# Expert layer of a decoder block: fp32 products on blocks of 64 tokens in two column halves, weights through a ring of 40 tiles

## The chip, the cores and the metric

The kernel runs on one core of a Trainium2 chip. Times are device microseconds of one execution. The engines are TensorE (PE in the profile, its weight loads PEld), VectorE (DVE), ScalarE (ACT), GpSimd (POOL) and SyncE (SP), which only issues DMAs. They run side by side and wait for one another through semaphores.

## What is computed

A decoder block for 1024 tokens of width 1024: adaLN modulation, a mixer with a pooling branch and a Mamba-2 branch, and then a mixture of experts. The change touches the last part, which is, cut to what matters:

```python
    weights = (gw * ew).reshape(-1)
    experts = (gsel * EXPERTS_PER_GROUP + ei).reshape(-1).astype(jnp.int32)
...
    def expert_block(args):
        xb, e = args
        a, g = jnp.split(xb @ w13[e], 2, axis=-1)
        return (jax.nn.silu(a) * g) @ w2[e]
...
    out = jnp.zeros((T, d), y.dtype).at[t_buf].add(y * w_buf[:, None].astype(y.dtype))
```

Each token has 2 of 32 experts; w13[e] is 1024x1024 and w2[e] 512x1024. The result, times the gate g2, is added to x, and a final RMSNorm follows. All is fp32. The number of tokens of each expert depends on the data. On the given inputs the reference's routing yields 21, 9, 14, 145, 62, 65, 112, 34, 117, 36, 69, 56, 37, 64, 27, 162, 71, 170, 38, 93, 29, 126, 61, 46, 35, 42, 60, 85, 72, 29, 40 and 21, together 2048. Rounded up expert by expert that is 35 blocks of 128 or 47 blocks of 64.

## The kernel before

The kernel runs its phases one after another, each in a block of its own with a barrier before it. The last, phase_experts, holds the routing, the experts and the final norm.

Routing (routing, line 1431) turns the logits into one-hot choices, counts the tokens of each expert, gives each expert whole blocks of BLOCK = 128 rows, and makes by matmul three things: a table of the expert of each block, tokens (for each row of each block the token number) and row_weight. SyncE, ScalarE, TensorE and VectorE read the number of blocks from the table (passes, line 1666) and loop over the blocks.

For each block, TensorE transposes the gathered rows (turn_x, line 1939), computes both halves of xb @ w13 over 8 weight tiles (up, line 1952), transposes the gated result of the block before (turn_s), and computes its product with the 4 tiles of w2 (down, line 1965). fp32 is made of fp32r products: each weight tile of 128x1024 is split by ScalarE into w_hi (hi, line 1806) and by VectorE into w_lo (lo, line 1876), x and s likewise, and product (line 99) issues three matmuls of 128x512 where one would do in exact arithmetic. So a tile costs TensorE six matmuls, and a block 72.

SyncE loads the weight tiles of a block into raw, 12 tiles, and skips a load where two neighbouring blocks have the same expert (pieces, line 1700). It can start only when the table is there. Split tiles lie in 6 slots.

POOL gathers the rows of a block from DRAM by an indirect DMA (gather_x, line 1761), four blocks ahead, multiplies a finished y by the gate g2 and adds it to x2 in DRAM by an indirect DMA that accumulates (start_y, line 1769). Before that, x_row and y_row, one column of tokens, are copied for the DMA. The next such DMA waits until the last has landed (finish_y), since two blocks may hold the same token. When all is added, SyncE reloads x2 and the final norm runs tile by tile.

Each line of the code below has the number that the profile gives. A matmul record of the profile carries the line of the helper product, 101 to 103, where it comes from there.

## Time and profile before

| | us |
|---|---|
| median of 3 runs | 2152.43 (2150.93 to 2153.84) |
| the profiled execution | 2153.84, its span 2152.1 |
| TensorE busy | 1979.1 (92%) |
| VectorE busy | 1422.2 (66%) |
| ScalarE busy | 973.3 (45%) |
| POOL busy | 575.3 (27%) |

The busy shares are means over the whole span. What the last stage does is read from windows of it; there the kernel's stages have different limits. A timeline row gives start, length, engine, line, operation, what is written and read, and in brackets how long the engine idled before and who released it. Matmul lengths contain the depth of the pipeline, so the distance of two starts is the time that one costs.

### The profile page before, as it was taken

The numbers are of one execution on the slowest core, as the hardware profiler recorded it, in microseconds if no ns is written. First come the engines' busy times: TensorE is split into PE (matmuls) and PEld (weight loads), VectorE is DVE, ScalarE is ACT, GpSimd is POOL, SyncE is SP. The second block draws the span as 40 slices with busy tenths as digits, with TensorE's granted clock in tenths as the row PEclk, the third lists the DMA queues.
The fourth block names the chain that finished last, engine by engine and source line by source line (L and its number), as shares of the span: only waits on it lengthen the run. The fifth ranks groups of instructions, "written<-read, shape, count | busy, mean of one in ns | idle before, by whom it ended". The sixth has DMA issues, their size and how long they took to land. (4 is left out here: it accounts for less than half of the span.)

```text
span 2152.1 us, 29576 instructions
## 1 busy us (share of the span) xinstructions
PE 1979.1 (92%) x9553; PEld 1573.4 (73%) x9553; DVE 1422.2 (66%) x1500; ACT 973.3 (45%) x1387; POOL 575.3 (27%) x412
## 2 busy tenths in 40 slices
PE   5789899989999998899999989959999999999992
PEld 3368778768877886687888868857777777777772
DVE  2656746674665567375222235459999999999994
ACT  2324412531341243134111122128888888888883
POOL 0012610540162045000000001023445453535431
PEclk9989999999999999999999999959999999999996
DMA  9732221312221222212222225347799977999994
GB/s 319 249 88 73 83 72 49 105 50 70 64 98 53 59 90 82 98 40 63 65 65 67 56 82 182 108 174 291 260 365 354 360 289 250 321 362 352 350 343 162
DMA packets 197938, 358.40 MB, mean 167 GB/s; under 512 B 18422, under 2 KB 126662, under 8 KB 197862
## 3 DMA queue, kind: packets, MB, share of 16 engines
q1 hardware_dynamic: 175046, 304.13, 40.1%
q0 software_dynamic: 13584, 29.04, 5.0%
q10 hardware_dynamic: 9234, 24.16, 3.4%
q8 instruction: 56, 0.92, 0.2%
q14 instruction: 18, 0.15, 0.0%
HBM read 341.25 MB, written 35.93 MB: 175 GB/s over the span
## 5 line engine op out<-in xcount | busy, mean ns | idle before, releaser
L1878 DVE TENSOR_TENSOR p_w_lo<-p_raw,p_w_hi 128x1024 fp32r<-128x1024 f32 x420 | 557.9, 1394 | 5.7 <-ACT p_w_hi L1811 4.9
L1811 ACT ACTIVATE p_w_hi<-p_raw 128x1024 fp32r<-128x1024 f32 x420 | 444.4, 1064 | 128.8 <-PE p_g L103 92.1
L101 PE MATMUL p_pair<-p_hT_hi,p_w_hi 128*128 128x512 f32 x1024 | 416.4, 407 | 18.0 <-POOL p_w_lo L592 14.2
L102 PE MATMUL p_pair<-p_hT_lo,p_w_hi 128*128 128x512 f32 x1024 | 401.2, 392 | 0.0
L103 PE MATMUL p_pair<-p_hT_hi,p_w_lo 128*128 128x512 f32 x1024 | 401.1, 392 | 0.0
L101 PEld LDWEIGHTS p_pair<-p_hT_hi,p_w_hi 128*128 128x128 f32 x1024 | 193.7, 189 | 66.1 <-issue 27.8
L102 PEld LDWEIGHTS p_pair<-p_hT_lo,p_w_hi 128*128 128x128 f32 x1024 | 193.9, 189 | 44.9 <-issue 6.7
L103 PEld LDWEIGHTS p_pair<-p_hT_hi,p_w_lo 128*128 128x128 f32 x1024 | 193.6, 189 | 41.4
L1771 POOL TENSOR_TENSOR p_yb<-p_yb,p_g 128x1024 f32<-128x1024 f32 x35 | 112.2, 3206 | 142.2 <-ACT p_yb L1831 142.2
L1109 DVE TENSOR_TENSOR p_w_lo<-p_raw,p_w_hi 128x1024 fp32r<-128x1024 f32 x36 | 44.1, 1225 | 153.8 <-ACT p_w_hi L1052 153.5
L101 PE MATMUL p_a<-p_w_hi,p_xT_hi 128*128 128x512 f32 x280 | 120.1, 429 | 14.4 <-DVE p_w_lo L1878 13.1
L101 PE MATMUL p_pair<-p_yh,p_w_hi 128*128 128x512 f32 x256 | 105.6, 413 | 26.5 <-DVE p_yl L817 26.5
L642 ACT ACTIVATE p_w_hi<-p_raw 128x1024 fp32r<-128x1024 f32 x56 | 59.4, 1060 | 147.6 <-PE p_pair L103 132.2
L101 PE MATMUL p_y<-p_w_hi,p_sT_hi 128*128 128x512 f32 x280 | 112.9, 403 | 4.4 <-DVE p_sT_lo L1897 4.4
L613 POOL TENSOR_TENSOR p_x_dec<-p_x_dt,p_gs 128x512 f32<-128x512 f32 x28 | 29.2, 1044 | 326.9 <-DVE p_x_dt L785 326.9
L1762 POOL COPY p_x_row<-p_tokens 128x1 uint32 (+1 forms) x35 | 69.2, 1979 | 167.4 <-PE p_x L1942 165.8
L102 PE MATMUL p_a<-p_w_lo,p_xT_hi 128*128 128x512 f32 x280 | 110.1, 393 | 0.0
L103 PE MATMUL p_a<-p_w_hi,p_xT_lo 128*128 128x512 f32 x280 | 110.0, 393 | 0.0
L101 PE MATMUL p_g<-p_w_hi,p_xT_hi 128*128 128x512 f32 x280 | 109.9, 392 | 0.0
L102 PE MATMUL p_y<-p_w_lo,p_sT_hi 128*128 128x512 f32 x280 | 109.8, 392 | 0.0
L103 PE MATMUL p_y<-p_w_hi,p_sT_lo 128*128 128x512 f32 x280 | 109.8, 392 | 0.0
L103 PE MATMUL p_g<-p_w_hi,p_xT_lo 128*128 128x512 f32 x280 | 109.7, 392 | 0.0
(351 smaller groups left out, 3746.2 us busy)
## 6 DMA issues: line engine op xcount, KB each, us to landing
p_raw<-in_w SPq DMA_DIRECT2D x384, 512.0 KB, 6.8
p_raw<-in_w_in SPq DMA_DIRECT2D x64, 512.0 KB, 4.1
p_ada<-in_ada_w SPq DMA_DIRECT2D x24, 1024.0 KB, 7.7
p_seg<-acs_rows ACTq DMA_DIRECT2D x32, 512.0 KB, 4.1
p_x<-in_x SPq DMA_DIRECT2D x16, 512.0 KB, 8.8
p_raw<-in_w_branch_ssd SPq DMA_DIRECT2D x16, 512.0 KB, 3.5
p_exp_l<-exp_rows ACTq DMA_DIRECT2D x56, 128.0 KB, 2.9
acc_ssd<-p_acc SPq DMA_DIRECT2D x8, 512.0 KB, 2.6
```

The lines of the kernel that those rows point to most:

```text
L101: pe.matmul(out, hi, rhs_hi, start=start, stop=False)
L102: pe.matmul(out, hi, rhs_lo, start=False, stop=False)
L103: return pe.matmul(out, lo, rhs_hi, start=False, stop=stop)
L613: pool.tensor_tensor(x_dec[:], x_dt[:], bc(gs[:, 2, c, :].unsqueeze(2), XG), ALU.mult).then_inc(xdec_made, 1)
L642: act.activation(w_hi[:, slot], raw[:, slot], ACT.Copy).then_inc(hi_made, 1)
L1109: dve.tensor_tensor(w_lo[:, slot], raw[:, slot], w_hi[:, slot].bitcast(F32), ALU.subtract).then_inc(lo_made, 1)
L1762: pool.tensor_copy(x_row[:], tokens[:, bass.ds(j, 1)]).then_inc(x_row_made, 1)
L1771: pool.tensor_tensor(yb[:], yb[:], g2[:], ALU.mult).then_inc(y_scaled, 1)
L1811: act.activation(w_hi[:, split_slot(i)], raw[:, slot], ACT.Copy).then_inc(hi_made, 1)
L1878: dve.tensor_tensor(w_lo[:, split_slot(i)], raw[:, raw_slot(i)], w_hi[:, split_slot(i)].bitcast(F32), ALU.subtract).then_inc(lo_made, 1)
```

## The change

The experts are computed in fp32 itself, without a split: hi, lo, x_hi, x_lo, s_hi, s_lo and product are gone from this phase. A block has 64 tokens. TensorE's stationary operand has 64 columns, and two matmuls go to the two column halves of the array (output partitions 0 to 63 and 64 to 127), each with its own 512 of the 1024 output columns. So xb holds 128 rows of 512: for row t and for row 64 + t the two halves of one token, and the DRAM tensors are addressed as 2048 half rows (halves). A job of TensorE is 24 matmul instructions: 8 tiles times 2 halves in up, 4 times 2 in down.

Every expert has at least one block, also if it had no token. The weights of all 32 experts are loaded once, in fixed order, through a ring of 40 tiles (12 tiles an expert), with addresses that don't depend on the table; SyncE starts at once and looks at the table only from tile 40 on, when it must wait for a slot. TensorE and VectorE run 32 loops, one for each expert, with bounds from the table; ScalarE and POOL have one loop. down() in a pass works on the job of the pass before, so VectorE copies the 4 tiles of w2 into a buffer w2 of their own in each job (w2_copy). ps_up, ps_s, ps_x and ps_y are one bank each, the scratch of routing lies where w2 and others lie later, and the final norm's tiles lie in the ring.

The diff, cut; of replaced lines only some are shown, since they are printed above:

```diff
-BLOCK = P
-MAX_BLOCKS = 2 * T // BLOCK + NE - 1
+BLOCK = 64
+MIN_JOBS = NE
+MAX_JOBS = (2 * T - NE) // BLOCK + NE
+NB = MAX_JOBS + 1
+KEEP_CLEAR = FF // P * D * 4
...
-        link(dve.tensor_copy(blocks_f[:], count_i[:]))
+        link(dve.tensor_scalar(blocks_f[:], count_i[:], 1.0, None, ALU.max))
...
+        dve.tensor_copy(kept.table[0:1, 0:NE + 1], ps_base[0:1, 0:NE + 1]).then_inc(table_made, 1)
+        dve.tensor_scalar(kept.table[0:1, NE + 1:NE + 2], ps_base[0:1, NE:NE + 1], -2.0, None, ALU.add).then_inc(table_made, 1)
...
-        dve.tensor_copy(tokens[:], token_f[:]).then_inc(tokens_made, 1)
+        dve.tensor_scalar(tokens[:], token_f[:], 2.0, half_no[:, 0:1], ALU.mult, ALU.add).then_inc(tokens_made, 1)
...
-        pe.matmul(ps_base[:, 0:NE], blocks_bf[:], kept.tri_strict[0:NE, 0:NE], start=True, stop=True)
-        pe.matmul(ps_base[0:NE, NE:NE + 1], kept.tri[0:NE, 0:NE], blocks_f[:], start=True, stop=True).then_inc(based, 1)
-        pe.wait_ge(past_made, 1)
-        pe.matmul(ps_cnt[0:1, 64:64 + MAX_BLOCKS + 1], kept.ones[0:NE, 0:1], past[:], start=True, stop=True)
-        pe.matmul(ps_cnt[0:1, 192:193], blocks_f[:], kept.ones[0:NE, 0:1], start=True, stop=True).then_inc(tabled, 1)
+        pe.matmul(ps_base[:, 0:NE + 1], blocks_bf[:], kept.tri_strict[0:NE, 0:NE + 1], start=True, stop=True).then_inc(based, 1)
...
+    NS = 40
+    ring = sb("ring", [P, NS, D])
+    ring_at = kept.end
+    xb = sb("xb", [P, HALF])
+    rows_at = sb.at
+    xT = sb("xT", [P, KT // 2, 2, BLOCK])
+    th = sb("th", [P, FF // 2])
+    s = sb("s", [P, FF // 2])
+    sT = sb("sT", [P, FT // 2, 2, BLOCK])
+    yw = sb("yw", [P, HALF])
+    yb = sb("yb", [P, HALF])
+    g2 = sb("g2", [P, HALF])
+    gf = sb("gf", [P, D])
...
+        w2 = sb("w2", [P, FT, D], at=scratch_at)
+        sb = Arena(nc, "p7", ring_at)
...
+        def jobs_before(eng, e):
+            return eng.value_load(kept.table[0:1, e:e + 1], min_val=e, max_val=MAX_JOBS - NE + e)
...
+        def slot(e, i):
+            return (e * NP + i) % NS
+        def landed(e, i):
+            return ((e * NP + i) // NS + 1) * 16
+        def halves(ap):
+            return ap.rearrange("t (h n) -> (t h) n", h=2)
...
+            sp.sem_inc(up_used, KT)
+            seen, jobs = -1, None
+            for e in range(NE):
+                for i in range(NP):
+                    old = e * NP + i - NS
+                    if old >= 0:
+                        old_e, old_i = old // NP, old % NP
+                        if seen < 0:
+                            sp.wait_ge(table_made, 1)
+                        if old_e != seen:
+                            seen, jobs = old_e, jobs_before(sp, old_e + 1)
+                        if old_i < KT:
+                            sp.wait_ge(up_used, jobs * KT + (old_i + 1))
+                        else:
+                            sp.wait_ge(w2_made, jobs * FT + (old_i - KT + 1))
+                    if i < KT:
+                        src = a["w13"][0, e, i * P:(i + 1) * P, :]
+                    else:
+                        src = a["w2"][0, e, (i - KT) * P:(i - KT + 1) * P, :]
+                    sp.dma_start(ring[:, slot(e, i)], src).then_inc(w_in[slot(e, i)], 16)
...
+            def add_y(j):
+                pool.tensor_copy(y_row[:], tokens[:, bass.ds(j, 1)]).then_inc(y_row_made, 1)
+                pool.wait_ge(y_read, j + 1 + CREDIT)
+                pool.tensor_tensor(yb[:], yw[:], g2[:], ALU.mult).then_inc(y_free, 1)
+                pool.wait_ge(y_row_made, j + 1 + CREDIT)
+                pool.wait_ge(y_free, j + 1 + CREDIT)
                 pool.sem_inc(y_row_seen, 1)
+                pool.indirect_dma_start(out=halves(dram["x2"]), in_=yb[:], in_offset=None, compute_op=ALU.add,
+                                        bounds_check=2 * T - 1, oob_is_err=False,
...
+            for j in range(1, 3):
+                pool.wait_ge(x_turned, j)
                 gather_x(j)
+            pool.wait_ge(x_turned, 3)
+            gather_x(3)
+            add_y(0)
+            with pool.Fori(2, m + 1) as j:
+                pool.wait_ge(x_turned, j + 2)
+                gather_x(j + 2)
+                pool.wait_ge(y_out, j * 16 - 16)
+                add_y(j - 1)
+            for k in range(2):
+                pool.wait_ge(y_out, m * 16 + 16 * k)
+                add_y(m + k)
+            pool.wait_ge(y_out, m * 16 + 32)
...
+            with act.Fori(1, n) as j:
+                gate(j)
+                x_keep(j + 1)
+                y_copy(j - 1)
+                s_keep(j)
+            y_copy(n - 1)
...
+            def w2_copy(j, e):
+                for k in range(FT):
+                    dve.wait_ge(w_in[slot(e, KT + k)], landed(e, KT + k))
+                    dve.wait_ge(down_used, j * FT + (k + 1))
+                    dve.tensor_copy(w2[:, k], ring[:, slot(e, KT + k)]).then_inc(w2_made, 1)
             row_weights_vector(dve)
+            dve.wait_ge(tokens_made, 1)
+            dve.memset(sT[:], 0.0).then_inc(s_kept, 1)
+            for k in range(FT):
+                dve.memset(w2[:, k], 0.0).then_inc(w2_made, 1)
+            before = 0
+            for e in range(NE):
+                after = jobs_before(dve, e + 1)
+                with dve.Fori(before, after) as j:
+                    gate(j)
+                    w2_copy(j, e)
+                before = after
...
+            def up(j, e):
+                pe.wait_ge(x_kept, j + 1)
                 for k in range(KT):
+                    pe.wait_ge(w_in[slot(e, k)], landed(e, k))
+                    w = ring[:, slot(e, k)].rearrange("p (m h n) -> p m h n", m=2, h=2)
+                    for h in range(2):
+                        mm = pe.matmul(ps_up[h * BLOCK:(h + 1) * BLOCK].rearrange("t (m n) -> t m n", m=2),
+                                       xT[:, k % 4, k // 4], w[:, :, h], start=(k == 0), stop=(k == KT - 1))
+                    mm.then_inc(up_used, 1)
+            def down(last):
+                pe.wait_ge(s_kept, last + 1)
+                pe.wait_ge(y_read, last + (CREDIT - 1))
                 for k in range(FT):
+                    pe.wait_ge(w2_made, last * FT + (k + 1))
+                    for h in range(2):
+                        mm = pe.matmul(ps_y[h * BLOCK:(h + 1) * BLOCK], sT[:, k % 2, k // 2],
+                                       w2[:, k, h * HALF:(h + 1) * HALF], start=(k == 0), stop=(k == FT - 1))
+                    mm.then_inc(down_used, 1)
             row_weights_tensor(pe)
             turn_x(0)
+            before = 0
+            for e in range(NE):
+                after = jobs_before(pe, e + 1)
+                with pe.Fori(before, after) as j:
+                    up(j, e)
+                    turn_x(j + 1)
+                    down(j)
+                    turn_s(j)
+                before = after
+            down(before)
```

In ScalarE's program, gate(j) is the tanh on 256 columns, x_keep(j) copies ps_x to xT, s_keep(j) copies ps_s to sT, and y_copy(j) copies ps_y times row_weight to yw after waiting for down_used and y_free. VectorE's gate(j) is two operations on 256 columns. turn_x has 4 transposes instead of 8, turn_s 2 instead of 4.

## Rows read from the trace of the kernel before

**Rows 1.** The page, part 1: busy time of each engine.

```profile
PE 1979.1 (92%) x9553; PEld 1573.4 (73%) x9553; DVE 1422.2 (66%) x1500; ACT 973.3 (45%) x1387; POOL 575.3 (27%) x412
```

**Rows 2.** Windows: stretch, busy time (instructions) by engine, clock, DMA share, GB/s.

```profile
core 0: us, PE busy (x) PEld busy (x) DVE busy (x) ACT busy (x) POOL busy (x), PEclk, DMA share, GB/s
...
1600.00:1700.00 100.00, 97.44 (x442) 76.11 (x441) 99.83 (x91) 81.52 (x94) 57.93 (x27) 1.00 0.98 360
```

**Rows 3.** Costliest groups of the page, part 5: the VectorE operation of the experts.

```profile
L1878 DVE TENSOR_TENSOR p_w_lo<-p_raw,p_w_hi 128x1024 fp32r<-128x1024 f32 x420 | 557.9, 1394 | 5.7 <-ACT p_w_hi L1811 4.9
```

**Rows 4.** Timeline at the start of the last stage: start, length, engine, line.

```profile
1407.38 0.53 POOL L1750 DMA_DIRECT2D p_g<-mod_rows  x1 [11.50 <-POOLq L1275]
...
1422.99 16.40 SPq L1690 DMA_DIRECT2D p_raw<-in_w  x8
...
1439.28 1.17 POOL L1765 DMA_INDIRECT p_xb<-h_rows,p_x_row  x1 [0.95 <-POOL p_x_row L1762]
...
1445.49 1.97 PE L1942 MATMUL p_x<-kept_ident,p_xb 128*128 128x128 f32 x8 [3.36 <-DMA p_xb<-h_rows,p_x_row]
```

**Rows 5.** Timeline at the end: last matmul, and the reload of x.

```profile
2118.51 0.39 PE L103 MATMUL p_y<-p_w_hi,p_sT_lo 128*128 128x512 f32 x1
...
2128.25 3.77 SPq L1742 DMA_DIRECT2D p_x<-x_rows  x8
```

**Rows 6.** Source view of single lines: duration ns least, median, most.

```profile
L903 PE MATMUL p_yd<-p_seg,p_x_dt x512: 272/273/323, 198.2 to 827.4; 128*64 128x128 f32 x171
...
L408 PE MATMUL p_ada<-p_ada,p_silu_z x384: 379/403/637, 8.9 to 100.5; 128*32 128x256 f32 x192
...
L909 PE MATMUL p_x<-p_x_dec,p_b_tok x56: 592/645/697, 199.2 to 820.9; 128*128 128x512 f32 x56
...
L1762 POOL COPY p_x_row<-p_tokens x35: 177/476/3880, 1437.3 to 2062.9; 128x1 uint32 x31, 128x1 uint32<-128x1 uint32 x4
```

**Rows 7.** Timeline of TensorE around line 903.

```profile
197.45 0.39 PE L101 MATMUL p_pair<-p_hT_hi,p_w_hi 128*128 128x512 f32 x1
197.68 0.39 PE L102 MATMUL p_pair<-p_hT_lo,p_w_hi 128*128 128x512 f32 x1
197.90 0.39 PE L103 MATMUL p_pair<-p_hT_hi,p_w_lo 128*128 128x512 f32 x1
198.22 1.09 PE L903 MATMUL p_yd<-p_seg,p_x_dt 128*64 128x128 f32 x16
199.25 1.12 PE L909 MATMUL p_x<-p_x_dec,p_b_tok 128*128 128x512 f32 x2
```

**Rows 8.** Timeline of TensorE at the loop's boundary, between two passes.

```profile
1518.48 0.66 PE L1949 MATMUL p_s<-kept_ident,p_s 128*128 128x128 f32 x4
1519.16 0.49 PE L101 MATMUL p_a<-p_w_hi,p_xT_hi 128*128 128x512 f32 x1
```

**Rows 9.** Groups by line and form: ScalarE from PSUM, and a one-input VectorE operation.

```profile
L1831 ACT ACTIVATE p_yb<-p_y,p_row_weight 128x512 f32<-128x512 f32 x70 | 43.8, 677 | 13.5 <-PE p_y L103 13.5
...
L330 DVE TENSOR_SCALAR p_x<-p_x,p_rstd 128x1024 f32<-128x1024 f32 x8 | 5.6, 748 | 0.0
```

**Rows 10.** Timeline of POOL in one pass.

```profile
1558.79 3.27 POOL L1771 TENSOR_TENSOR p_yb<-p_yb,p_g 128x1024 f32<-128x1024 f32 x1 [1.80 <-ACT p_yb L1831]
1562.01 1.18 POOL L1772 COPY p_y_row<-p_tokens 128x1 uint32 x1
1564.07 1.70 POOL L1775 DMA_INDIRECT x_rows<-p_yb,p_y_row  x1 [0.88 <-POOL p_y_row L1772]
```

**Rows 11.** DMA issues: count, size, median us from issue to landing.

```profile
p_raw<-in_w SPq DMA_DIRECT2D x384, 512.0 KB, 6.8
...
p_xb<-h_rows,p_x_row POOLq DMA_INDIRECT x35, 7.3
x_rows<-p_yb,p_y_row POOLq DMA_INDIRECT x35, 8.3
```

**Rows 12.** Windows of 5 us at the first jobs (columns as in rows 2).

```profile
1445.00:1450.00 5.00, 3.95 (x13) 3.16 (x14) 1.38 (x2) 1.20 (x2) 1.20 (x2) 0.50 1.02 413
1450.00:1455.00 5.00, 5.00 (x17) 3.91 (x16) 1.56 (x2) 2.15 (x3) 0.00 (x0) 0.67 1.03 407
```

More of the change, by code:

```diff
@@ L1428, in _, with routing @@
             route(TT - 1)
-def routing(nc, kept, start, ps_pos, ps_cnt, ps_base, ps_tok):
+def routing(nc, kept, start, rows_at, ps_pos, ps_cnt, ps_base, ps_tok):
     sb = Arena(nc, "p5", start)
@@ L1693, in load_w2 @@
-            def load_w2(e, i, k):
-                sp.dma_start(raw[:, raw_slot(i)], a["w2"][0, bass.ds(e, 1), k * P:(k + 1) * P, :]
-                             .rearrange("e p n -> p (e n)")).then_inc(w_in[raw_slot(i)], 16)
-            def slot_free(j, i):
-                sp.wait_ge(lo_made, after(j, i - NP))
-            def pieces(load, e, last, j, first, count, k0):
-                with sp.If_ne(e.val, last.val):
-                    for i in range(first, first + count):
-                        slot_free(j, i)
-                        load(e, i, k0 + i - first)
-                with sp.Else():
-                    for i in range(first, first + count):
-                        slot_free(j, i)
-                        sp.sem_inc(w_in[raw_slot(i)], 16)
@@ L1737, in _ @@
-            for i in range(FT):
-                slot_free(n + 1, i)
-                load_w2(e1, i, i)
+            sp.sem_inc(up_used, KT)
[18 more added lines that the diff above has]
+                    sp.dma_start(ring[:, slot(e, i)], src).then_inc(w_in[slot(e, i)], 16)
@@ L1803, in _ @@
             route_scalar(act)
-            n = passes(act)
-            def hi(j, i):
-                slot = raw_slot(i)
-                act.wait_ge(w_in[slot], (j + (KT + i) // NP) * 16 + 16)
-                if not (isinstance(j, int) and after(j, i) <= NS):
-                    act.wait_ge(used, after(j, i - NS))
-                act.activation(w_hi[:, split_slot(i)], raw[:, slot], ACT.Copy).then_inc(hi_made, 1)
-            def x_hi(j):
-                for b in range(2):
-                    act.wait_ge(x_turned, 2 * j + (b + 1))
-                    act.activation(xT_hi[:, 4 * b:4 * b + 4], ps_x[b][:].rearrange("p (k t) -> p k t", t=P),
-                                   ACT.Copy).then_inc(xh_made, 1)
@@ L1873, in _ @@
             route_vector(dve)
-            n = passes(dve)
-            def lo(j, i):
-                dve.wait_ge(hi_made, after(j, i))
-                dve.tensor_tensor(w_lo[:, split_slot(i)], raw[:, raw_slot(i)], w_hi[:, split_slot(i)].bitcast(F32),
-                                  ALU.subtract).then_inc(lo_made, 1)
-            def x_lo(j):
-                for b in range(2):
-                    dve.wait_ge(xh_made, 2 * j + (b + 1))
-                    ks = slice(4 * b, 4 * b + 4)
-                    dve.tensor_tensor(xT_lo[:, ks], ps_x[b][:].rearrange("p (k t) -> p k t", t=P),
-                                      xT_hi[:, ks].bitcast(F32), ALU.subtract).then_inc(xl_made, 1)
+            dve.wait_ge(table_made, 1)
@@ L1900, in _ @@
-            for i in range(-KT, NS - KT):
-                lo(0, i)
-            x_lo(0)
-            for i in range(NS - KT, NS - FT):
-                lo(0, i)
-            row_weights_vector(dve)
-            gate(0)
-            x_lo(1)
-            for i in range(NS - FT, NS):
-                lo(0, i)
-            with dve.Fori(0, n) as j:
-                s_lo(j)
-                for i in range(NS, KT + NS):
-                    lo(j, i)
-                gate(j + 1)
-                x_lo(j + 2)
-                for i in range(KT + NS, NP + NS):
-                    lo(j, i)
@@ L1946, in turn_s @@
             def turn_s(j):
                 pe.wait_ge(s_made, j + 1)
-                for k in range(FT):
+                for k in range(FT // 2):
                     mm = pe.transpose(ps_s[:, k * P:(k + 1) * P], s[:, k * P:(k + 1) * P], kept.ident[:])
                 mm.then_inc(s_turned, 1)
-            def up(j, p, first):
+            def up(j, e):
+                pe.wait_ge(x_kept, j + 1)
                 for k in range(KT):
-                    if k % 4 == 0:
-                        pe.wait_ge(xl_made, j * 2 + (k // 4 + 1))
-                    pe.wait_ge(lo_made, after(p, first + k))
-                    for b, out in enumerate((ps_a, ps_g)):
-                        half = slice(b * HALF, (b + 1) * HALF)
-                        slot = split_slot(first + k)
-                        mm = product(pe, out[:], xT_hi[:, k], xT_lo[:, k], w_hi[:, slot, half], w_lo[:, slot, half],
-                                     k == 0, k == KT - 1)
-                    mm.then_inc(used, 1)
@@ L1965, in down @@
-            def down(j, first, p):
-                pe.wait_ge(sl_made, j + 1)
-                pe.wait_ge(y_read, 2 * j + Y_CREDIT)
-                for k in range(FT):
-                    pe.wait_ge(lo_made, after(p, first + k))
-                    slot = split_slot(first + k)
-                    for b in range(2):
-                        half = slice(b * HALF, (b + 1) * HALF)
-                        mm = product(pe, ps_y[b][:], sT_hi[:, k], sT_lo[:, k], w_hi[:, slot, half], w_lo[:, slot, half],
-                                     k == 0, k == FT - 1)
-                    mm.then_inc(used, 1)
+                    pe.wait_ge(w_in[slot(e, k)], landed(e, k))
```

248 lines of the change are left out of this document (61 added, 187 removed).

## Prediction

> **What bounds the kernel now.** I read three views, in this order. First the page's engine shares: TensorE 92% busy, VectorE 66%, so no engine explains the whole span [rows 1]. Then the windows view, since the change touches only the last stage (from 1406 us on): in 100 us of it VectorE is busy 99.8, TensorE 97.4, ScalarE 81.5 and the DMA engines 0.98 of the time, at the full clock [rows 2]. Two engines and the DMA are all nearly full, so a gain needs all three to fall. Last the groups by line: VectorE makes w_lo 420 times, 12 tiles by 35 blocks, at 1.39 us, 16.7 us a block [rows 3]. From the first transposes at 1445.5 [rows 4] to the last matmul's end at 2118.9 [rows 5] it is 673 us, 19 for each of the 35 passes.
>
> **How many jobs.** The reference's routing of the given inputs gives 35 blocks of 128, which is the count of the trace [rows 3], and 47 blocks of 64, none of the experts being empty. So 35 passes of 19 us become 47 passes of a period P, and the sum is about P.
>
> **P from TensorE.** The new matmul has 64 stationary columns and 512 moving ones, in fp32. The trace has such halves at 128 moving columns (line 903: 512 records for 256 instructions, so an fp32 matmul is two records). Its records last 272 ns at least, line 408's of 256 columns 379, line 909's of 512 columns 592 [rows 6]: 165 ns and 0.833 ns a column, so a record holds the array for 107, 213 and 427 ns. Sixteen records of line 903 fit into 1.09 us [rows 7]. One after another they would need 16 x 0.107 + 0.165 = 1.88; with the two halves side by side 8 x 0.107 + 0.165 = 1.02. So the halves overlap, in fp32. A job has 12 weight tiles, each one pair of halves in two records: 24 steps of 0.427. Before, fp32r matmuls that hold the array for 213 start 0.22 to 0.23 apart [rows 7], so I take 0.435 (0.43 to 0.45) a step: 10.4 us. Six transposes: four reach over 0.66, of which 0.27 is the last one's own length [rows 8, 6], 0.13 each at most; I take 0.12, together 0.7.
> Four times a job TensorE changes between halves and the full array. Line 903 starts 0.32 after line 103, 0.1 more than the step before it; line 909 starts 1.03 after the first of line 903, where eight steps of 0.107 are 0.86, 0.17 more [rows 7]. From four transposes to the next matmul 0.68 pass instead of four times 0.11 [rows 8]. I take 0.2 (0.1 to 0.3) a change, 0.8 in all. A register load and a loop entry for each expert are new; TensorE's loop branch now lies between the two lines of [rows 8] and costs at most the 0.24 just counted. I take 0.2 a job (0 to 0.7, three such gaps). P = 10.4 + 0.7 + 0.8 + 0.2 = 12.1 (11.5 to 12.9).
> Here the skill speaks against the change: the page "TensorEngine Tiling (Array Packing)" of the Trainium skill, Key Properties, says that a change of tiling mode drains TensorE. With the 165 ns of depth from above added to 0.1 at each of the four changes, P would be 12.36 and the time 2077; rows 7 show 0.1 and 0.17, no more than part of a drain.
>
> **What lies beside it.** VectorE loses all w_lo, x_lo and s_lo work and gets four copies of 128x1024 fp32 a job. The nearest row is line 330 with 748 ns [rows 9], the dearest the w_lo operation with 1394 [rows 3]; with two gate operations on 256 columns of some 0.4 each it is 3.8 (to 6.4) of 12.1, free. ScalarE loses the 12 w_hi and keeps four operations, the longest 677 ns on 512 columns [rows 9]: 2.3 to 2.7. Both are hidden by the 12.1 of TensorE; that cover would be gone only at three times these costs. The chain of a job, tanh, two gate operations, then the transposes of s, is about 1.6 with its waits, under down() of the job before, 3.5. The copies of w2 wait for down() of the same pass, nothing but the next gate (7 us later) is queued behind them on VectorE, and they are wanted one up() (7 us) later: 4 x 0.75 fit, 4 x 1.39 too.
> POOL: its multiplication halves, 3.27 to about 1.6 [rows 10]. There is a chain that can't overlap itself, since the next scatter is built only when the last has landed: 8.3 us from issue to landing [rows 11], then y_row 1.18, multiplication 1.6, 0.88 to the issue [rows 10] = 12.0. That stands right below P. Each scatter has on the mean 87 real rows of 2 KB instead of 58 of 4 KB, so fewer bytes, and I take the chain as hidden. The gather: 0.5 (0.2 to 3.9) for x_row [rows 6], 0.9, 7.3 to land [rows 11], so 8.7 to 12.1 after its turn_x(), inside P except at the very worst. Queued behind POOL's wait for a landed scatter is the next gather, so a late scatter delays turn_x() one pass on.
> Routing: 64 instead of 48 columns in the block lists, and the table's three VectorE and two TensorE steps go; each under 1 us and of opposite sign, so nothing (-1 to +1).
>
> **DMA.** The weights are 384 tiles of 512 KB, 201.3 MB, before and after [rows 11]. Before they start at 1423; now they start with the stage, when POOL issues g2 at 1407.4 [rows 4], and fill 40 tiles. Gathers and scatters stay 2048 rows each, 16.8 MB. Weights alone run at 413 and 407 GB/s [rows 12]; mixed with gathers and scatters 360 at a share of 0.98 [rows 2]. So 218 MB need 528 to 606 us and the last tile lands between 1935 and 2013, if the ring never stops the queue. TensorE wants the last tiles at about 2008. The ring will stop the queue at experts of three jobs, and runs of single-job experts (12 tiles in 15 us for 12.1 of work) use the stock up; I count this in P's range.
>
> **Start and tail.** The first gather is issued at 1439.3 and its transposes begin at 1445.5 [rows 4]. Four transposes (half of 1.97) and ScalarE's copy bring the first up() to 1447.5. TensorE is at half clock there and rises at about 1453 (mean 0.50, then 0.67 [rows 12]); that loses some 3.3, and a queue full of tiles may delay the gather by 0 to 2 us. So counted at full speed the jobs start at 1451.5, and the last pass ends at 1451.5 + 47 x 12.1 = 2020.2. Behind it: y of the last but one (0.7 copy, 1.6, 0.9, landing 8.3), then the last one's, which waits for it (1.2, 1.6, 0.9, landing 5.5 as the queues empty): 20.7. Before, this is 9.4 (2118.9 to 2128.25), and then 23.9 to the end of the span [rows 5], which stays. The end is 2020.2 + 20.7 + 23.9 = 2064.8, against the profiled span of 2152.1. The median of the runs is 2152.4, 0.3 above that span, so I forecast 2065 us, 87 less. Each 0.1 us of P moves it by 4.7.
>
> **Rivals.**
> First, POOL's chain takes over. For it: 12.0 is next to 12.1, and the multiplication's 3.27 was measured beside a busy VectorE [rows 10]. If it doesn't halve, the chain is 13.6; in between, 13.0 gives 1451.5 + 611 + 44.6 = 2107 (2090 to 2135). Against it: VectorE will be idle two thirds of the time, and fewer bytes land. Chance 0.18.
> Second, DMA becomes the bound. If a gather or scatter packet of 2 KB costs as much as one of 4 KB, 16.8 MB weigh as 33.6, and 235 MB at 360 GB/s take 652 us, to 2059, and with 44.6 behind them 2104; with half of that surcharge 2036 and 2081. For it: a share of 0.98 now [rows 2]. Against it: 413 GB/s where weights run alone [rows 12]. Chance 0.12.
> The page "DMA: Bandwidth & Descriptors" of the Trainium skill, Specifications, gives an HBM limit of about 358 GB/s for a core. By that figure 226.5 MB (scatters read and write) would take 633 us and the time would be 2085, an estimate from that page; rows 12 show 413.
> Third, slower: the halves don't overlap at 512 moving columns. A job then takes 48 steps of 0.435, 20.9, and 1.7 beside, P = 22.6, which gives 1451.5 + 1062 + 44.6 = 2558. It decides from P = 14.0 on (2152 less start and tail, over 47), that is if a fifth of the overlap is lost. Against it stand the sixteen records in 1.09 [rows 7]; for it only that those are short. Chance 0.06, with whatever else might lift P above 14.0.
> Fourth, better than the sum: changes at 0.1 and nothing for the loops, P = 11.5 or below, 2037 or less. Chance 0.04.
> That the change doesn't do what it says has no place of its own: the order of the weights is fixed in the code, and 384 issues without a look at the table show it done.
>
> **How the numbers follow.** The forecast's own case, P from 11.6 to 12.6, 2041 to 2089, has 0.60. The range 2038 to 2120 takes in that, the DMA rival, and the POOL rival up to P = 13.3, and leaves out some 0.15. A measurement of this kernel tells 0.2%, 4 us, from no change. Faster by more than that: 0.60 + 0.18 + 0.12 + 0.04, less 0.02 for their upper ends, 0.92. Within: 0.01. Slower: 0.07.
>
> **What would show it.** Right: TensorE's records of the new matmuls last 592 ns and start in pairs 0.43 apart, 24 pairs a job; a pass lasts near 12.1; VectorE is under 50% busy in the loop; the DMA share is near 1 from 1408 to about 1459, then mostly above 0.9; POOL idles some 3 us a pass, waiting for TensorE. Wrong: TensorE waits in most passes for the gather, for y (ScalarE's copy, held by POOL) or for a weight tile; the clock falls in the loop; the pairs start 0.85 apart.

## The result and the profile after

| | us |
|---|---|
| before, median of 4 runs beside it | 2153.14 (2150.93 to 2154.59) |
| after, median of 4 runs | 2031.16 (2029.12 to 2031.64) |
| ratio, with its 95% interval | 0.9433 (0.9416 to 0.9449) |
| profiled execution after, its span | 2029.0 |

122 us less, where 87 were forecast; the time lies below the range's lower end of 2038. The sign and the reason hold. The terms of P, the tail and the start of the sum were too large.

The page of the kernel after, its engine shares and the groups of part 5 that the new code adds (line, engine, operation, shapes, count, then busy time and mean ns of one):

```profile
PE 1878.0 (93%) x9165; PEld 1245.4 (61%) x9165; DVE 936.0 (46%) x1190; ACT 519.6 (26%) x946; POOL 490.8 (24%) x476
...
L1864 PE MATMUL p_up<-p_ring,p_xT 128*64 128x512 f32 x1504 | 336.0, 599 | 0.7 <-ACT p_xT L1765 0.7
...
L1817 DVE COPY p_w<-p_ring 128x1024 f32<-128x1024 f32 x188 | 130.7, 695 | 37.4 <-PE p_y L1875 37.0
```

VectorE's share fell from 66% to 46% [rows 1]; the copies of w2 are 188, 47 passes of four. The windows of the loop, to be held against [rows 2]:

```profile
1500.00:1600.00 100.00, 100.00 (x470) 33.69 (x468) 32.59 (x54) 17.46 (x36) 42.02 (x44) 1.00 1.02 385
1600.00:1700.00 100.00, 100.00 (x470) 33.73 (x468) 29.82 (x51) 16.50 (x34) 42.13 (x43) 1.00 1.03 392
1700.00:1800.00 100.00, 100.00 (x468) 33.52 (x466) 31.76 (x52) 16.48 (x34) 44.43 (x44) 1.00 0.90 335
```

VectorE went from 99.8 to 30, ScalarE from 81.5 to 17, and TensorE to 100: it alone sets the pace. The DMA engines stay full (the 0.90 is a stretch of an expert with three jobs, in which the ring stops the queue), and move 385 to 392 GB/s at a share of 1.02 to 1.03 where they moved 360 at 0.98. One pass in the timeline of TensorE, the counterpart of [rows 7, 8]:

```profile
1609.97 0.44 PE L1854 MATMUL p_s<-kept_ident,p_s 128*128 128x128 f32 x2
1610.34 7.09 PE L1864 MATMUL p_up<-p_ring,p_xT 128*64 128x512 f32 x32
1617.36 0.66 PE L1848 MATMUL p_x<-kept_ident,p_xb 128*128 128x128 f32 x4
1617.95 3.65 PE L1875 MATMUL p_y<-p_w,p_sT 128*64 128x512 f32 x16
1621.53 0.44 PE L1854 MATMUL p_s<-kept_ident,p_s 128*128 128x128 f32 x2
```

From start to start, up() takes 7.02, turn_x() 0.59, down() 3.58, turn_s() 0.37: P = 11.56, and the 46 distances from one turn_s() to the next are all 11.56. (From start to start of up() the first is 14.43, since up(0) runs at half clock.) The 47th pass ends at 1991.7. Counted back from there with 47 x 11.56, the jobs start at 1448.4, and 37.3 lie between their end and that of the span; the estimates below use these two figures. The start of the first pass (TensorE), and POOL's last two accumulations, with the end of the chain that ended last (start, length, what), answer to [rows 4, 5]:

```profile
1443.88 1.12 PE L1848 MATMUL p_x<-kept_ident,p_xb 128*128 128x128 f32 x4 [3.19 <-DMA p_xb<-h_rows,p_x_row]
1445.68 9.96 PE L1864 MATMUL p_up<-p_ring,p_xT 128*64 128x512 f32 x32 [0.69 <-ACT p_xT L1765]
```

```profile
1994.52 1.60 POOL L1733 DMA_INDIRECT x_rows<-p_yb,p_y_row  x1 [0.86 <-issue]
1999.23 0.18 POOL L1727 COPY p_y_row<-p_tokens 128x1 uint32 x1 [3.10 <-DMA x_rows<-p_yb,p_y_row]
1999.37 1.25 POOL L1729 TENSOR_TENSOR p_yb<-p_yw,p_g 128x512 f32<-128x512 f32 x1
```

```profile
2001.45 3.57 DMA x_rows<-p_yb,p_y_row
...
2005.09 3.65 DMA p_x<-x_rows
```

The landings between 1460 and 1980, in the DMA view of that stretch (count, size, median us), answer to [rows 11]:

```profile
p_ring<-in_w SPq DMA_DIRECT2D x337, 512.0 KB, 15.9
p_xb<-h_rows,p_x_row POOLq DMA_INDIRECT x45, 6.7
x_rows<-p_yb,p_y_row POOLq DMA_INDIRECT x44, 7.9
```

### The profile page after: what moved, and what is told of

It is laid out like the page before. It is cut to its first block and busy times, and to the rows that moved or that the text cites. A ratio compares the mean times of both kernels' runs of the same rounds, so it can differ in the third digit from the quotient of the medians.

```text
span 2029.0 us, 26117 instructions
## 1 busy us (share of the span) xinstructions
PE 1878.0 (93%) x9165; PEld 1245.4 (61%) x9165; DVE 936.0 (46%) x1190; ACT 519.6 (26%) x946; POOL 490.8 (24%) x476
## 5 line engine op out<-in xcount | busy, mean ns | idle before, releaser
L1864 PE MATMUL p_up<-p_ring,p_xT 128*64 128x512 f32 x1504 | 336.0, 599 | 0.7 <-ACT p_xT L1765 0.7
L1864 PEld LDWEIGHTS p_up<-p_ring,p_xT 128*64 128x64 f32 x1504 | 104.5, 138 | 198.9 <-issue 197.8
L1875 PE MATMUL p_y<-p_w,p_sT 128*64 128x512 f32 x768 | 175.4, 598 | 1.0 <-ACT p_sT L1773 1.0
L1817 DVE COPY p_w<-p_ring 128x1024 f32<-128x1024 f32 x188 | 130.7, 695 | 37.4 <-PE p_y L1875 37.0
L1112 DVE TENSOR_TENSOR p_w_lo<-p_raw,p_w_hi 128x1024 fp32r<-128x1024 f32 x36 | 44.1, 1224 | 153.1 <-ACT p_w_hi L1055 152.8
L105 PE MATMUL p_pair<-p_yl,p_w_hi 128*128 128x512 f32 x256 | 104.1, 407 | 0.0
L106 PE MATMUL p_pair<-p_yh,p_w_lo 128*128 128x512 f32 x256 | 104.0, 406 | 0.0
L645 ACT ACTIVATE p_w_hi<-p_raw 128x1024 fp32r<-128x1024 f32 x56 | 59.4, 1061 | 147.3 <-PE p_pair L106 132.3
L753 DVE SCALAR_TENSOR_TENSOR p_xcT<-p_cvb,p_gp,p_xcT 128x1024 f32<-128x1024 f32 x72 | 92.5, 1285 | 2.6
L1733 POOL DMA_INDIRECT x_rows<-p_yb,p_y_row x47 | 75.8, 1614 | 41.1 <-issue 40.2
```

What stands on the lines that cost most here:

```text
L105: pe.matmul(out, hi, rhs_lo, start=False, stop=False)
L106: return pe.matmul(out, lo, rhs_hi, start=False, stop=stop)
L645: act.activation(w_hi[:, slot], raw[:, slot], ACT.Copy).then_inc(hi_made, 1)
L753: ins = dve.scalar_tensor_tensor(xcT[:, i, :], cvb[:, w:w + T], gp[:, 1 + w, i:i + 1], xcT[:, i, :], ALU.mult, ALU.add)
L1112: dve.tensor_tensor(w_lo[:, slot], raw[:, slot], w_hi[:, slot].bitcast(F32), ALU.subtract).then_inc(lo_made, 1)
L1733: pool.indirect_dma_start(out=halves(dram["x2"]), in_=yb[:], in_offset=None, compute_op=ALU.add, bounds_check=2 * T - 1, oob_is_err=False, ...
```

## The experiments

Each kernel is the one after with the edit shown, if nothing else is said. The theory is the prediction's, with the sizes of the profile after: the halves overlap, TensorE sets P, VectorE is off the path, and a change of tile shape costs a fixed time.

**Are the halves really side by side?** First the same matmuls, all of one half and then all of the other:

```diff
-                for k in range(KT):
-                    for h in range(2):
+                for h in range(2):
+                    for k in range(KT):
```

> The changed kernel with the same 24 matmul instructions a job in another order: all 8 tiles (or 4) for the first column half, then all for the second, so two neighbours in TensorE's queue use the same half. The result is the same. Theory (the halves overlap and TensorE alone sets the pass): 48 steps of 0.427 in place of 24, so the pass goes from 11.56 to 21.8 us and the time up by 47 x 10.25 = 482 us, to about 2512. Rival (a record costs TensorE 0.427 whatever the order, and what overlapped was only its bookkeeping; or something else than TensorE holds the pass at 11.56): the time stays near 2030.

2358.15 us (one execution), P = 18.53 from the second pass on. Its timeline:

```profile
1613.94 12.29 PE L1865 MATMUL p_up<-p_ring,p_xT 128*64 128x512 f32 x32
1626.15 0.66 PE L1848 MATMUL p_x<-kept_ident,p_xb 128*128 128x128 f32 x4
1626.74 5.42 PE L1878 MATMUL p_y<-p_w,p_sT 128*64 128x512 f32 x16
```

The order alone costs 327 us, so the overlap is real, but less than was expected. The weight loads of up() show why: they start 0.43 apart, one at a time, except around the change of half, where three, two and two start together (1619.14, 1619.57 and 1620.00). There the first few matmuls of the second half lie beside the last of the first. 32 steps of 0.427 are 13.66; up() takes 12.21, so that, with the 0.19 for the change of shape, nearly 4 steps were saved at that border, and in down() (5.35, where 16 steps are 6.83) as many. To price the overlap without such a border, both matmuls of every tile but the first of each product went to one half. The kernel then leaves out the second half's sum, and only its time is of use:

```diff
                     for h in range(2):
-                        mm = pe.matmul(ps_up[h * BLOCK:(h + 1) * BLOCK]...
+                        o = h if k == 0 else 0
+                        mm = pe.matmul(ps_up[o * BLOCK:(o + 1) * BLOCK]...
```

> In up() and down() both matmuls of a tile go to the first column half of the array, except for the first tile of each (the second half then keeps that tile's product only, so the output is not the reference's). The count, size and order of the matmuls stay. This prices what the change would cost if halves did not overlap, with no neighbouring half to slip beside, as was possible in the run with the halves in turn. Theory (the halves overlap completely in the changed kernel): 10 of the 12 tiles of a job go from two steps of 0.427 us to four, P = 11.56 + 10 x 0.854 = 20.1, span 1448.4 + 47 x 20.1 + 37.3 = 2430 us, slower than before. Rival (matmuls to one half overlap too, in part, as the 18.5 instead of 21.8 of the halves in turn might say): P near 17 to 18.5, 2285 to 2355.

2436.47 us (one execution), and a pass takes 20.13 (20.1 expected):

```profile
1612.01 13.09 PE L1865 MATMUL p_up<-p_ring,p_xT 128*64 128x512 f32 x32
1625.03 0.66 PE L1848 MATMUL p_x<-kept_ident,p_xb 128*128 128x128 f32 x4
1625.61 6.22 PE L1877 MATMUL p_y<-p_w,p_sT 128*64 128x512 f32 x16
```

up() is 13.02, that is 30 steps of 0.427 and 0.21. A tile costs 0.854 with both halves in use and 1.708 with one: in the kernel after the overlap is complete. It is worth 8.57 us a pass for 10 tiles, and without it the change would lose.

**What is fp32 alone worth?** The kernel before with its blocks of 128, its splits cut to two columns, and one fp32 matmul where product() issued three fp32r ones:

```diff
-    w_hi = sb("w_hi", [P, NS, D], F32R)
+    w_hi = sb("w_hi", [P, NS, D])
...
-                        mm = product(pe, out[:], xT_hi[:, k], xT_lo[:, k], w_hi[:, slot, half], w_lo[:, slot, half],
-                                     k == 0, k == KT - 1)
+                        mm = pe.matmul(out[:], xT_hi[:, k], w_hi[:, slot, half], start=(k == 0), stop=(k == KT - 1))
```

> The kernel before with one part of the change alone: fp32 products in place of three fp32r ones, the full array, 35 blocks of 128. ScalarE still copies each weight tile (without rounding), VectorE's subtractions are cut to 2 columns. Theory (fp32 pays only with the column halves and the smaller blocks): a tile costs 2 x 2 x 0.427 = 1.71 us, 12 of them 20.5, with transposes 1.3 and changes 0.2 to 0.6 the pass is 22.0 to 22.5 in place of 18.96, 35 passes: +106 to +124 us against before, 2260 to 2278. Rival (VectorE's w_lo was what held the pass, and taking its 16.7 us away brings most of the gain): 2030 to 2150, faster than before.

2255.78 us, ratio 1.047 (1.0451 to 1.0489), slower; a pass takes 21.92, just under the 22.0 to 22.5 expected. In its window VectorE is at 20%, TensorE at 100, and records of 592 ns make a tile four records of 0.427:

```profile
1600.00:1700.00 100.00, 100.00 (x273) 46.94 (x272) 19.87 (x76) 70.82 (x82) 25.52 (x23) 1.00 0.89 311
```

An fp32 tile on the whole array costs 1.71 us where six fp32r matmuls at 0.22 cost 1.3 [rows 7]. Taking the load off VectorE alone loses; what gains is the smaller block, which the two halves make cheap: 47 passes of 11.56 instead of 35 of 19. In fp32 a tile costs 0.854 for 64 rows and 1.71 for 128, the same for each row, but 47 blocks of 64 have 3008 rows and 35 blocks of 128 have 4480. The third combination, blocks of 64 with the fp32r products, was not run. If the weights are split for each block as before, VectorE alone would need 47 x 16.7 [rows 3] = 785 us for it, more than the 673 before; that is an estimate.

**What does a change of tile shape cost?** The four transposes of x are cut in two, the second part between the first and second tile of down(), six changes a job instead of four:

```diff
                     up(j, e)
-                    turn_x(j + 1)
-                    down(j)
+                    turn_x(j + 1, (0,))
+                    down(j, True)
```

> The changed kernel with turn_x in two parts, the second between the first and second tile of down(), so that TensorE changes mode six times a job. No further wait is added. Theory (0.16 us a change): pass 11.88, +15 us, 2046. Rival (the 0.16 comes from waits at the borders, of which none is added): 2031.

2048.3 us, ratio 0.9509 (0.9495 to 0.9522), P = 11.86: two changes cost 0.30.

```profile
1622.40 0.44 PE L1850 MATMUL p_x<-kept_ident,p_xb 128*128 128x128 f32 x2
1622.77 1.08 PE L1880 MATMUL p_y<-p_w,p_sT 128*64 128x512 f32 x4
1623.78 0.44 PE L1850 MATMUL p_x<-kept_ident,p_xb 128*128 128x128 f32 x2
1624.15 1.08 PE L1880 MATMUL p_y<-p_w,p_sT 128*64 128x512 f32 x4
```

Two transposes take 0.37 from start to start, 0.16 more than 2 x 0.107, and one tile of down() 1.01 (4 records in two steps of 0.427, and 0.16). Each such border is also one between transposes and products, so the cost could belong to that. The run on blocks of 128 decides it, since it has the same borders with 128*128 tiles on both sides:

```profile
1611.91 1.04 PE L1942 MATMUL p_x<-kept_ident,p_xb 128*128 128x128 f32 x8
1612.78 7.03 PE L1973 MATMUL p_y<-p_w_hi,p_sT_hi 128*128 128x512 f32 x16
1619.65 0.60 PE L1949 MATMUL p_s<-kept_ident,p_s 128*128 128x128 f32 x4
1620.09 1.02 PE L1961 MATMUL p_a<-p_w_hi,p_xT_hi 128*128 128x512 f32 x2
```

Eight transposes take 0.87, down() 6.87 and four transposes 0.44, which is 8 x 0.107, 16 x 0.427 and 4 x 0.107 with 0.01 to 0.04 left over. So the 0.16 comes with the change of shape.

The other way, two changes: x is turned right before s, into two PSUM banks so that ScalarE can copy in two parts, and ScalarE copies the turned s before y.

```diff
-                    turn_x(j + 1)
                     down(j)
+                    turn_x(j + 1)
                     turn_s(j)
```

> The changed kernel with turn_x next to turn_s, both behind down(), so that TensorE changes between column halves and the full array twice a job in place of four times; ScalarE copies the turned x in two parts of two blocks, from two banks, so that up() can begin after the first. Theory (a change costs 0.16 us, and nothing else holds the pass): pass 11.24, -15 us, 2016 (2014 to 2022, the upper end if the copy of x is late or a weight tile is). Rival 1 (the 0.16 belongs to the semaphore waits and not to the change of mode, and stays): 2031. Rival 2 (the DMA is the next limit at once): 2022 to 2031, with TensorE waiting for tiles.

2022.81 us (2021.61 to 2024.36), ratio 0.9390 (0.9376 to 0.9403), P = 11.36. That is 0.8 us above the range of the theory and inside that of the second rival. But the wait that is there is not one for a weight tile; it is for ScalarE's copy of x:

```profile
1609.31 0.38 ACT L1767 ACTIVATE p_xT<-p_x 128x256 f32<-128x256 f32 x1 [3.41 <-PE p_x L1851]
1609.33 0.38 PE L1860 MATMUL p_s<-kept_ident,p_s 128*128 128x128 f32 x2
...
1609.75 0.20 PEld L1873 LDWEIGHTS p_up<-p_ring,p_xT 128*64 128x64 f32 x4 [0.27 <-ACT p_xT L1767]
```

up() begins 0.06 after the end of ScalarE's copy of the first 256 columns. So the copy was cut at 128:

```diff
-                    act.activation(xT[:, 2 * b:2 * b + 2]..., (ps_x, ps_pos)[b][:, 0:2 * P], ACT.Copy)
+                    act.activation(xT[:, b:3 * b + 1]..., (ps_x[:, 0:P], ps_pos[:, 0:3 * P])[b], ACT.Copy)
```

> The version with two changes of tile shape a job (up, down, turn_x, turn_s), in which ScalarE's copy of x is now cut at 128 of the 512 columns instead of at 256, so that up() can begin after the transpose and the copy of the first 128. Theory (what kept that version at P = 11.36 is the wait of up() for the first copy, 0.27 us a pass): TensorE's transposes take 0.107 x 6 + 0.16, the copy of 128 columns about 0.3, so the wait falls to 0 to 0.15, P = 11.1 to 11.25, and the time to 2010 to 2018 us, against 2022.8. Rival (the pass is held at about 11.36 by something else, such as the DMA queues, since 47 x 4.19 MB x 32/47 in 531 us are about 400 GB/s): 2021 to 2024.

2017.09 us (2014.45 to 2019.49), ratio 0.9358 (0.9346 to 0.9371), P = 11.26 from the second pass on:

```profile
1605.53 0.33 PE L1851 MATMUL p_x<-kept_ident,p_xb 128*128 128x128 f32 x1
1605.70 0.49 PE L1851 MATMUL p_pos<-kept_ident,p_xb 128*128 128x128 f32 x3
1606.02 0.38 PE L1860 MATMUL p_s<-kept_ident,p_s 128*128 128x128 f32 x2
1606.34 7.09 PE L1873 MATMUL p_up<-p_ring,p_xT 128*64 128x512 f32 x32
```

So 0.10 of the pass was the wait for the copy, and the rest is 0.30 below 11.56 for two changes, the price that six changes had shown. It beats the kernel after by 14 us.

**What does the start cost?** TensorE idles before its first job, with the granted clock at 0.50. Four matmuls without use fill this time, in the version above:

```diff
             row_weights_tensor(pe)
+            pe.wait_ge(w_in[0], 16)
+            for n in range(4):
+                pe.matmul(ps_up[:, 0:2 * P], kept.ident[:], ring[:, 0, 0:2 * P], start=True, stop=True)
             turn_x(0)
```

> The same, and TensorE gets four matmuls of 128x256 fp32 without use (into p_up, which up(0) overwrites) between the routing and the first turn_x(), where it idles 3.2 us with the granted clock at 0.50. Theory (the 3.1 us that the first pass loses at half clock come from TensorE's idling before it): the clock is up when up(0) begins or soon after, up(0) takes 7 to 8.5 instead of 9.96 us, and the time falls by 1.5 to 3 us against the version without it. Rival (the clock rises when it would have risen anyway, or the fillers hold up turn_x(0)): no difference, or 0 to 1 us longer.

2016.62 us (2013.50 to 2018.34), against 2017.09: the two can't be told apart. The trace shows the mechanism all the same: the fillers and up(0), then the window at 1445, first without the fillers and then with them.

```profile
1439.99 3.39 PE L1891 MATMUL p_up<-p_ring,kept_ident 128*128 128x256 f32 x8
...
1444.67 7.09 PE L1873 MATMUL p_up<-p_ring,p_xT 128*64 128x512 f32 x32 [0.60 <-ACT p_xT L1767]
```

```profile
1445.00:1450.00 5.00, 3.91 (x12) 1.77 (x14) 2.32 (x3) 0.77 (x2) 1.22 (x2) 0.50 1.02 409
1445.00:1450.00 5.00, 5.00 (x26) 2.05 (x24) 0.10 (x1) 0.00 (x0) 1.04 (x1) 1.00 1.03 409
```

The clock is 1.00 (2.4 GHz) with the fillers and 0.50 (1.2 GHz) without, and up(0) lasts 7.09 instead of 8.64 in the profile of the kernel without them (9.96 in the kernel after). So 1.5 us of up(0) can be had; that the whole time falls by it is not shown, since these runs don't resolve it.

**Are the early loads worth anything?** SyncE waits for the table before its first load:

```diff
+            sp.wait_ge(table_made, 1)
             sp.sem_inc(up_used, KT)
```

> The changed kernel, but SyncE waits for the routing's table before the first weight load, as it did before the change, some 14 us later. Theory (the DMA had 8 us to spare at the end and a hole of some 15 us at 1760): 0 to +4 us, 2030 to 2035, since expert 0's tiles are there by the first job either way. Rival (the early start is a part of the gain, the DMA being the co-limit): +10 to +14 us, 2041 to 2045.

2031.29 us, ratio 0.9428 (0.9415 to 0.9441): no difference, and the passes after the first are 11.56, though the DMA share of 1400 to 1420 is now 0.10:

```profile
1400.00:1420.00 20.00, 6.88 (x69) 6.10 (x67) 9.11 (x49) 2.92 (x5) 2.79 (x9) 0.50 0.10 39
```

The early start gives nothing as long as TensorE holds P at 11.56.

**And the ring's depth?** NS = 16 instead of 40.

```diff
-    NS = 40
+    NS = 16
```

> The changed kernel with a ring of 16 weight tiles in place of 40. Theory (TensorE waits for nothing because 40 tiles cover the runs of experts with one job): with 16 tiles only 4 of the next expert's 12 are there when its first job starts, the rest come at 1.3 us each while up() wants one each 0.86, so TensorE waits for tiles at most expert changes; my recurrence with 1.29 us a tile gives +45 us, about 2075 (2060 to 2100). Rival (the depth is not used): within 4 us of 2030.

2076.94 us, ratio 0.9643 (0.9628 to 0.9658), 46 above the kernel after. Most passes stay at 11.56, those of single-job experts in a row rise up to 18.25 (from turn_x() to turn_x()). Its waits (engine, line, waited for: us, times, longest):

```profile
PEld p_up L1864 <- DMA p_ring<-in_w: 79.0, 70, 2.3
PE p_up L1864 <- DMA p_ring<-in_w: 29.9, 52, 1.9
```

A single-job expert needs 12 tiles, 6.29 MB, which take 16.0 us at 392 GB/s, for 11.56 of work. The stock of 40 tiles bridges these.

**How near is POOL's chain?** Two more multiplications of 1.27 in it:

```diff
+                pool.wait_ge(y_free, j + CREDIT)
+                for z in extra:
+                    pool.tensor_tensor(z[:], yw[:], g2[:], ALU.mult)
                 pool.tensor_tensor(yb[:], yw[:], g2[:], ALU.mult).then_inc(y_free, 1)
```

> The changed kernel with two more multiplications of 128x512 on POOL in each job, ahead of the real one, into tiles that nobody reads; 2 x 1.27 us = 2.54 us. Theory (POOL's chain scatter, y_row, multiplication, next issue is 8.0 + 0.2 + 1.3 + 0.9 = 10.4 long and has 1.2 us to spare in a pass of 11.56; lengthened it takes the pass over): pass 12.9 to 13.1, so 47 x 1.4 = +66 us, 2096 (2085 to 2110). Rival (the chain is not closed, a later scatter only shifts): 2030 to 2034.

2079.65 us, ratio 0.9654 (0.9636 to 0.9672). That is below the 2085 to 2110 expected. Passes are between 11.56 and 15.4, (2075.3 - 1448.4 - 37.3) / 47 = 12.5 on the mean, and POOL waits for its own scatters:

```profile
POOL p_y_row L1728 <- DMA x_rows<-p_yb,p_y_row: 152.9, 41, 5.6
PEld p_x L1852 <- DMA p_xb<-h_rows,p_x_row: 56.9, 28, 3.3
```

The chain takes over in about half of the passes; the others stay at 11.56. It was somewhat shorter than expected (12.9 to 13.1). Without the two operations it is at most 12.5 less 2.5, 10 on the mean, and the landings vary. The medians of the kernel after add up to much the same: 7.9 + 0.18 + 1.27 + 0.88 = 10.2. So the chain lies some 1.5 below P there, not 0.1 as in the prediction.

**What is next behind TensorE?** In the version with P = 11.26, up() multiplies by 128 of 512 columns in four of its eight tiles; every transfer stays.

```diff
+                        c = 64 if 1 <= k <= 4 else FF // 2
-                                       xT[:, k % 4, k // 4], w[:, :, h], start=(k == 0), stop=(k == KT - 1))
+                                       xT[:, k % 4, k // 4], w[:, :, h, 0:c], start=(k == 0), stop=(k == KT - 1))
```

> What bounds next, if TensorE were shorter. The version with two changes of tile shape and a first copy of 128, in which up() multiplies by only 128 of the 512 columns in its second to fifth weight tile (the rest of those products is left out, so the output is not the reference's); every load, copy, gather and scatter stays. TensorE's own part of a pass falls from 11.26 by 4 x 2 x (0.427 - 0.107) = 2.56 to 8.7 us, which alone would give 2017 - 47 x 2.56 = 1897. Theory (DMA is the next bound): 218 MB of weights, gathers and scatters, from 1408 us on at the 385 to 409 GB/s of the changed kernel's windows, need 533 to 566 us, so the last weight tile lands between 1943 and 1976, and with one last up(), down() and the tail of 37 behind it the time is 1990 to 2020; TensorE waits for weight tiles. Rival (POOL's chain of one scatter after another is next): landing 8.0, y_row 0.18, multiplication 1.28, 0.88 to the issue, P = 10.3, so about 1448 + 484 + 37 = 1970, and the waits are for y and gathers.

2013.4 us (two executions), ratio 0.9343 (0.931 to 0.9376). With all of the work the ratio was 0.9358 (0.9346 to 0.9371), so the two can't be told apart, where TensorE alone would give 120 us. Its windows and waits:

```profile
1500.00:1900.00 400.00, 330.21 (x1858) 139.96 (x1856) 128.09 (x208) 68.56 (x171) 156.16 (x174) 0.93 1.04 392
```

```profile
POOL p_y_row L1728 <- DMA x_rows<-p_yb,p_y_row: 161.8, 41, 5.6
...
PEld p_x L1851 <- DMA p_xb<-h_rows,p_x_row: 70.2, 36, 3.5
...
PEld p_up L1874 <- DMA p_ring<-in_w: 53.8, 48, 2.3
```

TensorE is busy 83%, at a mean clock of 0.93, the DMA engines 1.04. Both expectations show, in different passes: where the experts have several jobs most passes take 9.9 to 11.3, near POOL's chain (some take 8.7, TensorE's own time), and runs of single-job experts 13 to 19.6, the pace of the weights. The DMA engines are full throughout (1.03 from 1410 to 1962, at 392 GB/s), and the last tile is waited for until 1962, within the 1943 to 1976 of the DMA theory. So the whole is the DMA's time. The version with P = 11.26 is thus within 4 us (medians) to 7 us (spans, 2017.0 and 2009.8) of what the transfers allow, and the kernel after within 18.

## Why the prediction was right and wrong

**What held.** The change trades a load on three engines for one on TensorE. VectorE's and ScalarE's new work is hidden (copies of w2 at 695 ns, below both ends of 0.75 and 1.39; gate 421). There are 47 passes; a record lasts 599 ns, and they start in pairs; the multiplication on POOL takes 1.28 (1.6 was taken); POOL waits 3.40 for turn_x() in the pass at 1606. The final part of 23.9 us is 23.9 again (2005.09 to 2029.0). The third rival was the one that could have turned the sign, and its price was right: the run on one half measured 0.854 more a tile, where the prediction's steps gave 0.87.

**What failed: the terms of P.** The terms gave 12.16, entered as 12.1; the trace has 11.56. Where the 0.60 went:
- 24 steps of 0.435, "so I take 0.435 (0.43 to 0.45)", are 10.24 at the 0.427 that [rows 6] had given: 0.20. The surcharge came from fp32r matmuls [rows 7]; here nothing lies between two steps.
- Six transposes at 0.12 are 0.107: 0.08.
- Four changes at 0.2 are 0.68 together (0.19, 0.16, 0.17 and 0.16, each the distance less its steps): 0.12.
- The register load and loop entry, taken at 0.2 a job, are nothing: none of the 46 distances shows them, whether the expert changes or not. The bound of 0.24 came from [rows 8], read as the place of the loop's branch. It is not: the loop of the kernel before begins with turn_s(), so the branch lies ahead of both lines. Both are also 128*128, so the 0.24 is no change of shape either. With fp32 products at the same place it is 0.01 (the run on blocks of 128); what it was with fp32r stays open.

All four had been rounded upward. 0.54 x 47 = 25.4 of the 35.8 us between the sum (2064.8) and the span. P was still within its bounds of 11.5 to 12.9: with 11.56 alone the sum is 2039.4. What took the time below the range is that its lower end of 2038 allowed next to nothing for start and tail, which gave the other 10.4.

Between the version with six changes and that with two, a change costs 0.15 us, and the four borders in the kernel after show 0.16 to 0.19. The page "TensorEngine Tiling (Array Packing)" of the Trainium skill, Key Properties, says that a change of tiling mode drains TensorE. The trace agrees: there is a cost, and it is about the depth of 0.165 us from [rows 6]. The prediction's figure of 2077 by that rule had set this depth on top of 0.1; the two were the same time seen twice, and the 0.17 of [rows 7] was already the whole of it.

**What failed: the tail.** "Landing 8.3 ... landing 5.5": the last two scatters landed in 4.5 and 3.6, and the last weight load is issued at 1967.8, so that the queues are empty then. The 7.9 holds beside weights. No row gave the 5.5, and the trace before had a nearer figure: its last scatter, issued at 2123.68 (shown below), had landed by the reload at 2128.25 [rows 5], 4.57 later. y_row is 0.18, not 1.2. The part between the last pass and the reload is 13.4 instead of 20.7: 7.3 of the 35.8.

**What failed: the start.** Full-speed-equivalent 1448.4 instead of 1451.5, 3.1 of the 35.8. The gather was issued 2.2 earlier (1437.12 against 1439.28), since the token numbers are ready sooner, and the full queue delayed it by little: 6.76 from issue to the first transpose against 6.21. That up(0) runs at half clock was right (9.96 instead of 7.02).

**The rivals.** POOL's chain was named as standing "right below P"; it stood at 10, since y_row fell to 0.18 and the multiplication more than halved. The POOL rows before were taken beside a VectorE at 99.8%. The last pass of the trace before shows the same two operations with VectorE idle (window, then timeline):

```profile
2119.00:2123.00 4.00, 0.00 (x0) 0.00 (x0) 0.00 (x0) 1.27 (x2) 2.46 (x2) 0.92 0.00 0
```

```profile
2120.38 2.33 POOL L1771 TENSOR_TENSOR p_yb<-p_yb,p_g 128x1024 f32<-128x1024 f32 x1 [7.53 <-ACT p_yb L1831]
2122.66 0.18 POOL L1772 COPY p_y_row<-p_tokens 128x1 uint32 x1
2123.68 1.60 POOL L1775 DMA_INDIRECT x_rows<-p_yb,p_y_row  x1 [0.84 <-POOL p_y_row L1772]
```

Half of 2.33 is 1.17, and with 0.18 for y_row the chain would have come to 10.5 in the prediction (8.3 + 0.18 + 1.17 + 0.88), not 12.0. The rival rested on the wrong rows.

DMA as the bound: not at P = 11.56, as the rate rose to 392 GB/s, but it is the next one, 18 us away. The range of 360 to 413 GB/s held; the upper figure was not of weights alone, as a gather issued at 1448.58 was in flight in both windows of [rows 12]. The prediction's estimate of 2085 from the page "DMA: Bandwidth & Descriptors" of the Trainium skill, Specifications, took its 358 GB/s for a core as the limit; the windows show 392 GB/s for 400 us. The page "HBM Reference" of the Trainium skill, Specifications (TRN2), says that a core that streams alone goes above its share, and with that they agree. The fourth rival, P = 11.5 or below, is the nearest to what came. It was given 0.04, too little for the case that none of four upward roundings is needed.

## What to carry to other kernels

Where a period is multiplied by 47, take each term at its measured value and put the doubt into the range, on both sides: four small additions of safety cost 25 us, and a stall that is seen in one place should be counted once. Interleave the column halves instruction by instruction, and group the work so that the tile shape changes seldom, 0.15 us each time. After a large gain, price the next bound by leaving work out: here it showed that less than 1% is left without fewer bytes. And where the change empties an engine, look for rows in which that engine idles already: the last pass before had POOL's times of after.

## What the hardware showed unexpectedly

- Matmuls of the other half start beside running ones even without interleaving, but only nearly 4 steps of 0.427 around the change of half (P = 18.53 with halves in turn, against the 21.8 expected of none).
- One core held 385 to 393 GB/s over windows of 100 us with gathers and accumulating scatters among the weights (335 in the one where the ring stops the queue). The kernel before moved 360 in the window of [rows 2], at a share of 0.98.
- POOL's operations are faster while VectorE idles. In the same kernel, the one before, the multiplication of 128x1024 takes 3.27 beside a full VectorE [rows 10] and 2.33 beside an idle one, the copy of y_row 1.18 and 0.18. In the kernel after, with VectorE at 30%, they are 1.27 for half the elements and 0.31 in the median (0.18 to 0.76). The DMA engines idle in that last pass too. In the pass before it they also idle while VectorE works, and there the two operations take 2.60 and 1.18: y_row goes with VectorE, the multiplication only in part. No run tried it by itself.
- A scatter of half as large rows lands in 7.9 beside weights, hardly less than 8.3 [rows 11], and in 3.6 to 4.5 without them, where the large one took 4.57. That points to the filling of the queues rather than the bytes.
